# RMSNorm statistics per tile, and merge prefetches issued behind the first chunk's weights

## The chip, the cores and the metric

One Trainium2 chip, all 8 cores. Each core computes one of the eight batch elements with the same program, and the cores exchange nothing. The metric is the device time in microseconds (us) of the slowest core.

## What is computed

One layer of an encoder block on x of 2048 tokens by 1024 features (float32):

```python
x = x + 0.5 * swiglu(rmsnorm(x, g1), w_gate1, w_up1, w_down1)      # FFN 1, inner width 2816
h = rmsnorm(x, g_mix)
q, k, v of three mixers = h @ w_in                                  # columns 0 to 3583
y_mem  = memory_attention(...)       @ w_br_mem                     # 256 memory tokens
y_na   = neighbourhood_attention(...) @ w_br_na                     # windows on a 2-D grid, with bias
y_diff = differential_attention(...) @ w_br_diff                    # two softmax maps, ALiBi
g = sigmoid(h @ w_gate + b_gate)                                    # one gate for each branch
x = x + (g0 * y_na + g1 * y_diff + g2 * y_mem) @ w_out
x = x + 0.5 * swiglu(rmsnorm(x, g2), w_gate2, w_up2, w_down2)      # FFN 2
return rmsnorm(x, g_final)
# rmsnorm(x, g) = x * rsqrt(mean(x * x) + 1e-6) * g
```

## The kernel before

The tokens lie in 16 tiles of 128 (`xs`, float32, in SBUF for the whole run). A norm writes `hT`, the normed tokens transposed, bf16, on which all projections run.

**Order of work.** Load of x, norm 1, FFN 1, norm 2, memory K/V, memory attention, `merge(0)`, neighbourhood attention, `merge(1)`, differential attention, `merge(2)`, output projection, norm 3, FFN 2, final norm and output.

**Queues and waits.** The program is a list of operations in the order in which Python adds them. Each engine runs its own in that order, with waits worked out from declared reads and writes. Three rules of this list matter:

- DMAs wait and are waited for by *stream*, a counter that several DMAs share. Whoever waits for one DMA of a stream waits for all DMAs of it that stand ahead of the waiting operation in the list, not only for the one it needs:

```python
if dop.is_dma:
    key = ("d", dop.stream)
    val = stream_value_before(dop.stream, op.idx)
```

- `P.fence()` makes the next operation of every engine wait for the last operation of each engine and for every stream used so far, by the same rule: a load that is added after the fence, on a stream used before it, counts if it stands ahead of the waiting operation.
- A load into a buffer whose former content came by a DMA of the same stream waits for that stream, so that two loads in a row into old buffers of one stream land one after the other.

SP's queue issues the loads of x, `par` (gains and biases, behind x), `alib` and the outputs. POOL's queue issues all weight loads, and `nabt`, the neighbourhood bias.

**Norm** (`norm_to_hT`, lines 369 to 391). 16 times a Square with row sum on ACT (L371); then one Ln (L358) and one Exp (L360) on 16 columns give `rstd` of all tiles; then for each tile a scaled copy to bf16 on ACT (L378), eight transposes on PE (L383), and a multiplication by the gain from PSUM to `hT` on DVE (L386). Two buffers `hb` and two PSUM banks alternate. It is called three times. The memory stage (L513 to L526) norms its two tiles in another way: the scaled copy is a DVE `tensor_scalar` (L518), and the list has for each tile L518, transposes (L523), L526.

**FFN** (`ffn`). Gate and up matmuls (L423, L428), Silu on ACT (L435), product on DVE (L437), down projection (L444) with the residual addition on DVE (L448), in four groups; the last group's L448 writes the tiles of x one by one. The output projection adds to x with L896.

**Merge** (`merge`, L608). Eight chunks `c` of 128 output columns; each loads a branch weight (`wbrs`) and a gate weight (`wgts`), two buffers each, streams `wm0` and `wm1`, and runs 4 times 4 + 8 matmuls (L623, L628). Ahead of `merge(0)` and `merge(1)` the list has a prefetch for the stage behind: three w_in blocks (`load_win`, L601) and `nabt` or `alib`.

**Tail** (L904 to L919). Squares, one Ln and Exp, then for each tile a DVE multiplication into one of two buffers (L915) and an output DMA, all on the stream `out`.

Of the kernel before, what the change touches and what calls it, by code (L numbers as in the profile page):

```python
# [6 lines left out]
F32 = mybir.dt.float32  # L7
BF16 = mybir.dt.bfloat16
AF = mybir.ActivationFunctionType
ALU = mybir.AluOpType  # L10

S = 2048
D = 1024
NT = 16
# [7 lines left out]
O_NQ, O_NK, O_NV, O_DQ, O_DK, O_DV, O_MQ = 0, 512, 1024, 1536, 2048, 2560, 3072  # L22
# [271 lines left out]
def build_nc():  # L294
# [12 lines left out]
    wbr_d = [din("w_br_mem", [512, D]), din("w_br_na", [512, D]), din("w_br_diff", [512, D])]  # L307
# [5 lines left out]
    alibi_d = din("alibi", [4, 128, ALW])  # L313
    nab_d = din("nab", [8, 21, 128, 128])
    y_d = nc.dram_tensor("y", [S, D], F32, kind="ExternalOutput").ap()

    xs = nc.alloc_sbuf_tensor("xs", [128, NT, D], F32)
# [3 lines left out]
    stat = nc.alloc_sbuf_tensor("stat", [128, 64], F32)  # L321
# [3 lines left out]
    def rv(off, nbytes, dt, pat=None, **kw):  # L325
        assert off % 4 == 0 and nbytes % 4 == 0 and off + nbytes <= RB
        v = R[:, off // 4:(off + nbytes) // 4]
        if dt is not F32:
            v = v.bitcast(dt)
        if pat:  # L330
            v = v.rearrange(pat, **kw)
        return v
# [9 lines left out]
    P = Prog(nc, same_engine_sync=SAME_ENGINE_SYNC)  # L342

    for i in range(4):
        P.dma("sp", lambda e, i=i: e.dma_start(
            out=xs[:, 4 * i:4 * i + 4, :],
# [5 lines left out]
    def wload(dst, src2d, key, stream, pat="(k p) n -> p k n"):  # L352
        P.dma("pool", lambda e: e.dma_start(out=dst, in_=src2d.rearrange(pat, p=128)),
              writes=[key], stream=stream)

    def rstd_ops(ss_ap, out_ap, n, rkeys, wkey, width):
        tmp = stat[:, 48:48 + width]
        P.add("act", lambda e: e.activation(out=tmp, in_=ss_ap, func=AF.Ln, scale=1.0 / n, bias=epsb[:, 0:1]),  # L358
              reads=list(rkeys) + ["epsb"], writes=["stat_tmp"])
        P.add("act", lambda e: e.activation(out=out_ap, in_=tmp, func=AF.Exp, scale=-0.5),  # L360
              reads=["stat_tmp"], writes=[wkey])

    epsb = nc.alloc_sbuf_tensor("epsb", [128, 1], F32)
# [5 lines left out]
    def norm_to_hT(gcol, hb, junk, trpool):  # L369
        for t in range(NT):  # L370
            P.add("act", lambda e, t=t: e.activation(out=junk, in_=xs[:, t, :], func=AF.Square,  # L371
                                                      accum_out=ss[:, t:t + 1]),
                  reads=[("xs", t)], writes=["junk", ("ss", t)])
        rstd_ops(ss, rstd, D, [("ss", t) for t in range(NT)], "rstd", 16)
        for t in range(NT):
            hbt = hb[t % 2]
            hk = ("hb", t % 2)
            P.add("act", lambda e, t=t, hbt=hbt: e.activation(  # L378
                out=hbt, in_=xs[:, t, :], func=AF.Copy, scale=rstd[:, t:t + 1]),
                reads=[("xs", t), "rstd"], writes=[hk])  # L380
            pb, pk = trpool.next()
            for k in range(KD):
                P.add("pe", lambda e, k=k, hbt=hbt, pb=pb: e.transpose(  # L383
                    out=pb[:, k * 128:(k + 1) * 128], in_=hbt[:, k * 128:(k + 1) * 128], identity=identb[:]),
                    reads=[hk, "identb"], writes=[pk])
            P.add("dve", lambda e, t=t, pb=pb: e.tensor_tensor(  # L386
                out=hT[:, :, t * 128:(t + 1) * 128],
                in0=pb[:, 0:1024].rearrange("p (k n) -> p k n", k=KD),
                in1=par[:, gcol:gcol + KD].unsqueeze(2).to_broadcast([128, KD, 128]),
                op=ALU.mult),  # L390
                reads=["par"], writes=[("hT", t), pk])
# [209 lines left out]
    def load_win(cols):  # L601
        s = wctr[0] % 2
        wctr[0] += 1
        for i, c0 in enumerate(cols):
            wload(wsl[s][i], win_d[:, c0:c0 + 128], ("wsl", s, i), "wsl%d" % s)
        return s

    def merge(bi, wbr, first):  # L608
        wbrs = [rv(SB + i * 1024, 1024, BF16, "p (k n) -> p k n", k=4) for i in range(2)]
        wgts = [rv(SB + 2048 + i * 2048, 2048, BF16, "p (k n) -> p k n", k=KD) for i in range(2)]  # L610
        sigs = [rv(SB + 6144 + i * 2048, 2048, F32) for i in range(2)]
        tts = [rv(SB + 24704 + i * 2048, 2048, F32) for i in range(2)]
        gidx = {0: 2, 1: 0, 2: 1}[bi]
        ev = 0
        for c in range(KD):
            sl = c % 2
            wload(wbrs[sl], wbr[:, c * 128:(c + 1) * 128], ("wbr", sl), "wm%d" % sl)
            wload(wgts[sl], wgate_d[:, gidx * 1024 + c * 128:gidx * 1024 + (c + 1) * 128], ("wgt", sl), "wm%d" % sl)
            for n in range(4):
                py, pyk = poolA.next()  # L620
                pg, pgk = poolB.next()
                for k in range(4):
                    P.add("pe", lambda e, k=k, py=py, sl=sl, n=n: e.matmul(  # L623
                        py, lhsT=wbrs[sl][:, k, :], rhs=oT[:, k, n * 512:(n + 1) * 512],
                        start=(k == 0), stop=(k == 3)),
                        reads=[("wbr", sl), ("oT", k, n)], writes=[pyk])
                for k in range(KD):
                    P.add("pe", lambda e, k=k, pg=pg, sl=sl, n=n: e.matmul(  # L628
                        pg, lhsT=wgts[sl][:, k, :], rhs=hT[:, k, n * 512:(n + 1) * 512],
                        start=(k == 0), stop=(k == KD - 1)),  # L630
                        reads=[("wgt", sl)] + [("hT", t) for t in range(4 * n, 4 * n + 4)], writes=[pgk])
                sg = sigs[ev % 2]
                tt = tts[ev % 2]
                sgk, ttk = ("sig", ev % 2), ("tt", ev % 2)
                ev += 1
                bcol = 32 + gidx * 8 + c
                P.add("act", lambda e, sg=sg, pg=pg, bcol=bcol: e.activation(  # L637
                    out=sg, in_=pg, func=AF.Sigmoid, bias=par[:, bcol:bcol + 1]),
                    reads=["par"], writes=[sgk, pgk])
                mslice = mergedT[:, c, n * 512:(n + 1) * 512]  # L640
                if first:
                    P.add("dve", lambda e, sg=sg, py=py, mslice=mslice: e.tensor_tensor(
                        out=mslice, in0=py, in1=sg, op=ALU.mult),
                        reads=[sgk], writes=[("mT", c, n), pyk])
                else:
                    P.add("dve", lambda e, sg=sg, py=py, tt=tt: e.tensor_tensor(
                        out=tt, in0=py, in1=sg, op=ALU.mult), reads=[sgk], writes=[ttk, pyk])
                    P.add("dve", lambda e, tt=tt, mslice=mslice: e.tensor_tensor(
                        out=mslice, in0=tt, in1=mslice, op=ALU.add), reads=[ttk], writes=[("mT", c, n)])

    for h in range(4):
# [19 lines left out]
        def stage_b(u, h=h):  # L671
# [20 lines left out]

        pipeline(units, stage_a, stage_b, 1)
    P.fence()
    na_pre = {0: (load_win([O_NQ, O_NK, O_NV]), True)}
    P.dma("pool", lambda e: e.dma_start(out=nabt, in_=nab_d[0:2].rearrange("h v k q -> k h v q")),
          writes=["nabt"], stream="nab")
    merge(0, wbr_d[0], True)
    P.fence()
    vaugn = vaug[:, :, 0:130].rearrange("p t (h c) -> p t h c", h=2)  # L700
    P.add("dve", lambda e: e.memset(qT[64:128, :], 0.0), writes=[("qT", n) for n in range(4)])
# [79 lines left out]

        pipeline(units, stage_a, stage_b, 1)
    P.fence()
    df_pre = {0: load_win([O_DQ, O_DK, O_DV])}
    P.dma("sp", lambda e: e.dma_start(out=alib, in_=alibi_d[0]), writes=["alib"], stream="alibi")
    merge(1, wbr_d[1], False)
    P.fence()
    vt = vaug[:, :, 0:128]
    tA = rv(SB + 28800, 2048, F32)
# [112 lines left out]
    ffn(w2g, w2u, w2d, "f2")  # L902

    gfin = rv(83968, 4096, F32)  # L904
    outb = [rv(88064 + i * 4096, 4096, F32) for i in range(2)]
    P.dma("sp", lambda e: e.dma_start(out=gfin, in_=gfin_d[:, :]), reads=[("xs", 0)], writes=["gfin"], stream="gfin")
    junk_o = rv(96256, 2048, BF16)
    for t in range(NT):
        P.add("act", lambda e, t=t: e.activation(out=junk_o, in_=xs[:, t, :], func=AF.Square,
                                                  accum_out=ss[:, t:t + 1]),  # L910
              reads=[("xs", t)], writes=["junk", ("ss", t)])
    rstd_ops(ss, rstd, D, [("ss", t) for t in range(NT)], "rstd", 16)
    for t in range(NT):
        ob = outb[t % 2]
        P.add("dve", lambda e, t=t, ob=ob: e.scalar_tensor_tensor(  # L915
            out=ob, in0=xs[:, t, :], scalar=rstd[:, t:t + 1], in1=gfin, op0=ALU.mult, op1=ALU.mult),
            reads=[("xs", t), "rstd", "gfin"], writes=[("ob", t % 2)])
        P.dma("sp", lambda e, t=t, ob=ob: e.dma_start(out=y_d[t * 128:(t + 1) * 128, :], in_=ob),
              reads=[("ob", t % 2)], stream="out")  # L919
    counts = P.emit(final_wait_streams=["out"])  # L920
    return nc, counts

# [39 lines left out]
```

How the kernel before makes its waits and increments, by code:

```python
            def run(engname, eng):  # L209
                for op in per_eng[engname]:
                    wl = waits_of[op.idx]
                    attach = None
                    if ATTACH_WAIT and wl and not op.is_dma:
                        attach = wl[-1]
                        wl = wl[:-1]
                    for key, val in wl:
                        sem = st_sem[key[1]] if key[0] == "d" else eng_sem[key[1]]
                        eng.wait_ge(sem, val)
                    ins = op.fn(eng)
                    if attach is not None:
                        key, val = attach
                        sem = st_sem[key[1]] if key[0] == "d" else eng_sem[key[1]]
                        ins._wait_ge(sem, val)
                    if op.is_dma:
                        ins.then_inc(st_sem[op.stream], 16)
                    elif op.signal:
                        ins.then_inc(eng_sem[op.eng], 1)
                if engname == "sp":
                    for s in final_wait_streams:
                        eng.wait_ge(st_sem[s], stream_count[s])
```

## Time and profile before

| | |
|---|---|
| median of 3 runs | 2493.57 us (2493.24 to 2495.74) |
| profiled execution: its time | 2495.48 us |
| its span, core 5, the slowest | 2493.9 us |
| PE, DVE, ACT, POOL busy | 83%, 40%, 36%, 5% of the span |
| chain that ended last | PE 70%, DVE 12%, ACT 9%, DMA 7% |
| spans of the 8 cores | 2478.9 to 2493.9 us |
| granted TensorE clock, mean | 0.919 to 0.928 of full |

A line such as L386 is a line of the kernel. "Idle before <-releaser" is how long the engine had been idle and what ended it. The granted clock is 1.00 at 2.4 GHz and 0.50 at 1.2 GHz; in the first 70 us it reads 1.00 throughout, although the weight loads of the transposes there take what they take at 0.50 later.

### The profile page before, as it was taken

How to read it: one execution, taken by the hardware profiler on the slowest of the kernel's cores; microseconds unless marked ns; L12 is line 12 of the kernel's file. 1: busy time of each engine (PE TensorE's matmuls, PEld its weight loads, DVE VectorE, ACT ScalarE, POOL GpSimd, SP SyncE). 2: the span in 40 equal slices, each digit the busy share in tenths (PEclk: the TensorE clock that was granted, in tenths of full speed). 3: DMA queues.
4: the chain of work that ended last, by engine and by line, in shares of the span. 5: the costliest groups of instructions: out<-in, count | busy, mean ns of one | idle time of the engine just before them, and what ended most of it. 6: DMA issues, size and time to landing. Idle time of an engine off the chain costs nothing.

```text
span 2493.9 us, 27584 instructions; the slowest of 8 cores (2478.9 to 2493.9 us)
## 1 busy us (share of the span) xinstructions
PE 2063.6 (83%) x11424; PEld 950.3 (38%) x11424; DVE 991.5 (40%) x1576; ACT 896.6 (36%) x1502; POOL 120.3 (5%) x140
## 2 busy tenths in 40 slices
PE   1999999976769999598787787877878599999990
PEld 1444444433324777243232232322334244444430
DVE  1332323262312222255757657577334223232343
ACT  5201010162312566125757757577214210101030
POOL 1000000000011000110000000000100100000000
PEclk9999999977679999799899999999889799999995
DMA  9223221013073342532020000000330632312003
GB/s 216 41 34 43 34 34 18 1 21 48 1 66 32 34 39 24 71 30 22 1 46 0 33 1 1 33 1 1 38 47 1 97 47 34 43 26 34 1 9 135
DMA packets 148780, 89.57 MB, mean 36 GB/s; under 512 B 89776, under 2 KB 137008, under 8 KB 148144
## 3 DMA queue, kind: packets, MB, share of 16 engines
q0 software_dynamic: 143104, 61.12, 21.0%
q1 hardware_dynamic: 5552, 26.70, 3.2%
q8 instruction: 89, 1.46, 0.2%
q14 instruction: 35, 0.29, 0.0%
HBM read 140.54 MB, written 8.39 MB: 60 GB/s over the span
## 4 chain that ended last, share of the span: by engine, by line
PE 70%; DVE 12%; ACT 9%; DMA 7%; issue 2%; POOL 0%; DVEq 0%; SPq 0%; POOLq 0%; ACTq 0%
PE B L444 12%; PE B L423 12%; PE B L428 12%; PE B L628 7%; PE B L560 6%; DVE R L834 5%; ACT R L837 5%; PE B L623 3%; PE B L844 3%; PE B L892 2%; DVE hT L386 2%; DMA xs<-x 2%; PE B L827 2%; DMA y<-R 1%; PE B L847 1%
## 5 line engine op out<-in xcount | busy, mean ns | idle before, releaser
L435 ACT ACTIVATE R<-B 128x512 f32<-128x512 f32 x176 | 105.2, 598 | 777.3 <-PE B L423 777.3
L834 DVE TENSOR_TENSOR R<-B,R 128x512 f32<-128x512 f32 x512 | 346.0, 691 | 50.4 <-PE B L827 40.7
L837 ACT ACTIVATE R<-R 128x512 bf16<-128x512 f32 x512 | 322.7, 631 | 120.2 <-DVE R L834 101.3
L423 PE MATMUL B<-hT,R 128*128 128x512 bf16 x1408 | 334.6, 381 | 26.0 <-DMA R<-ffn_w_up 26.0
L428 PE MATMUL B<-hT,R 128*128 128x512 bf16 x1408 | 332.9, 379 | 0.0
L437 DVE TENSOR_TENSOR R<-B,R 128x512 bf16<-128x512 f32 x176 | 121.7, 692 | 512.7 <-PE B L428 512.7
L444 PE MATMUL B<-R 128*128 128x512 bf16 x1408 | 310.2, 379 | 0.0
L844 PE MATMUL B<-R 128*128 128x512 bf16 x512 | 201.7, 394 | 40.4 <-ACT R L837 21.0
L448 DVE SCALAR_TENSOR_TENSOR xs<-B,xs 128x512 f32<-128x512 f32 x256 | 177.0, 691 | 132.5 <-PE B L444 129.6
L423 PEld LDWEIGHTS B<-hT,R 128*128 128x128 bf16 x1408 | 138.1, 98 | 193.0 <-issue 28.3
L428 PEld LDWEIGHTS B<-hT,R 128*128 128x128 bf16 x1408 | 137.9, 98 | 166.6 <-issue 0.8
L444 PEld LDWEIGHTS B<-R 128*128 128x128 bf16 x1408 | 134.5, 98 | 174.5 <-DVE xs L448 22.7
L827 PE MATMUL B<-R 128*128 128x512 bf16 x512 | 197.7, 389 | 0.0
L847 PE MATMUL B<-R 128*128 128x512 bf16 x512 | 197.0, 385 | 0.0
L628 PE MATMUL B<-hT,R 128*128 128x512 bf16 x768 | 186.1, 386 | 0.0
L560 PE MATMUL B<-hT,R 128*128 128x512 bf16 x640 | 156.6, 409 | 15.4 <-DMA R<-w_in 7.3
L637 ACT ACTIVATE R<-B,par 128x512 f32<-128x512 f32 x96 | 66.1, 689 | 251.3 <-PE B L628 251.3
L623 PE MATMUL B<-R 128*128 128x512 bf16 x384 | 101.5, 388 | 65.0 <-DMA R<-w_gate 65.0
L844 PEld LDWEIGHTS B<-R 128*128 128x128 bf16 x512 | 50.1, 98 | 251.1 <-ACT R L837 239.3
L628 PEld LDWEIGHTS B<-hT,R 128*128 128x128 bf16 x768 | 76.4, 99 | 94.4 <-issue 6.6
L560 PEld LDWEIGHTS B<-hT,R 128*128 128x128 bf16 x640 | 66.2, 105 | 105.8 <-issue 30.0
L383 PE MATMUL B<-identb,R 128*128 128x128 bf16 x384 | 43.8, 285 | 72.4 <-ACT R L378 61.2
(111 smaller groups left out, 1757.1 us busy)
## 6 DMA issues: line engine op xcount, KB each, us to landing
R<-ffn_w_gate POOLq DMA_DIRECT2D x22, 512.0 KB, 5.8
R<-ffn_w_up POOLq DMA_DIRECT2D x22, 512.0 KB, 5.6
R<-ffn_w_down POOLq DMA_DIRECT2D x6, 1536.0 KB, 13.0
xs<-x SPq DMA_DIRECT2D x4, 2048.0 KB, 29.9
y<-R SPq DMA_DIRECT2D x16, 512.0 KB, 2.6
R<-alibi SPq DMA_DIRECT2D x4, 1984.0 KB, 8.1
R<-w_in POOLq DMA_DIRECT2D x28, 256.0 KB, 4.6
R<-w_gate POOLq DMA_DIRECT2D x24, 256.0 KB, 4.3
```

Of the source, the lines that this page charges most:

```text
L423: P.add("pe", lambda e, k=k, pg=pg, sl=sl, cc=cc, n=n: e.matmul(pg, lhsT=wgs[sl][:, k, cc * 128:(cc + 1) * 128], rhs=hT[:, k, n * 512:(n + ...
L428: P.add("pe", lambda e, k=k, pu=pu, sl=sl, cc=cc, n=n: e.matmul(pu, lhsT=wus[sl][:, k, cc * 128:(cc + 1) * 128], rhs=hT[:, k, n * 512:(n + ...
L444: P.add("pe", lambda e, c=c, po=po, t=t, j=j, wd=wd, ncg=ncg: e.matmul(po, lhsT=actT[:, c, t * 128:(t + 1) * 128], rhs=wd[:, c, j * 512:(j ...
L448: P.add("dve", lambda e, po=po, t=t, j=j: e.scalar_tensor_tensor(out=xs[:, t, j * 512:(j + 1) * 512], in0=po, scalar=0.5, in1=xs[:, t, j * ...
L560: P.add("pe", lambda e, k=k, n=n, pb=pb: e.matmul(pb, lhsT=slot_ap[:, k, :], rhs=hT[:, k, n * 512:(n + 1) * 512], start=(k == 0), stop=(k ...
L623: P.add("pe", lambda e, k=k, py=py, sl=sl, n=n: e.matmul(py, lhsT=wbrs[sl][:, k, :], rhs=oT[:, k, n * 512:(n + 1) * 512], start=(k == 0), ...
L628: P.add("pe", lambda e, k=k, pg=pg, sl=sl, n=n: e.matmul(pg, lhsT=wgts[sl][:, k, :], rhs=hT[:, k, n * 512:(n + 1) * 512], start=(k == 0), ...
L827: P.add("pe", lambda e, m=m, kt=kt, n=n, pb=pb: e.matmul(pb, lhsT=kT[:, kt * 128:(kt + 1) * 128], rhs=QAB[m][:, n * 512:(n + 1) * 512], st ...
L834: P.add("dve", lambda e, sp_=sp_, pb=pb, off=off: e.tensor_tensor(out=sp_, in0=pb, in1=alib[:, off:off + 512], op=ALU.add), reads=["alib"] ...
L837: P.add("act", lambda e, sp_=sp_, E=E: e.activation(out=E, in_=sp_, func=AF.Exp), reads=[spk], writes=[ek])
L844: P.add("pe", lambda e, E=E, kt=kt, ob=ob: e.matmul(ob, lhsT=vt[:, kt, :], rhs=E, start=(kt == 0), stop=(kt == NT - 1)), reads=[ek, ("v", ...
L847: P.add("pe", lambda e, E=E, kt=kt, sb=sb: e.matmul(sb, lhsT=onesb, rhs=E, start=(kt == 0), stop=(kt == NT - 1)), reads=[ek, "onesb"], wri ...
```

## The change

- In `norm_to_hT`, Ln and Exp are done for each tile right behind its Square, on one column; the scaled copy moves from ACT to a DVE `tensor_scalar`. The list now has for each tile Square, Ln, Exp, `tensor_scalar`, transposes, L386's multiplication.
- In `merge(0)` and `merge(1)` the prefetch is added through a callback behind the two weight loads of chunk 0 and ahead of the chunk's matmuls.
- In the tail, Ln and Exp are done for each tile, and there are four output buffers for two; the stream `out` stays one.

```diff
--- before.py
+++ after.py
@@ -371,13 +371,18 @@
             P.add("act", lambda e, t=t: e.activation(out=junk, in_=xs[:, t, :], func=AF.Square,
                                                       accum_out=ss[:, t:t + 1]),
                   reads=[("xs", t)], writes=["junk", ("ss", t)])
-        rstd_ops(ss, rstd, D, [("ss", t) for t in range(NT)], "rstd", 16)
-        for t in range(NT):
+            tmp1 = stat[:, 48 + t:49 + t]
+            P.add("act", lambda e, t=t, tmp1=tmp1: e.activation(out=tmp1, in_=ss[:, t:t + 1], func=AF.Ln,
+                                                                scale=1.0 / D, bias=epsb[:, 0:1]),
+                  reads=[("ss", t), "epsb"], writes=[("lnt", t)])
+            P.add("act", lambda e, t=t, tmp1=tmp1: e.activation(out=rstd[:, t:t + 1], in_=tmp1, func=AF.Exp,
+                                                                scale=-0.5),
+                  reads=[("lnt", t)], writes=[("rstd", t)])
             hbt = hb[t % 2]
             hk = ("hb", t % 2)
-            P.add("act", lambda e, t=t, hbt=hbt: e.activation(
-                out=hbt, in_=xs[:, t, :], func=AF.Copy, scale=rstd[:, t:t + 1]),
-                reads=[("xs", t), "rstd"], writes=[hk])
+            P.add("dve", lambda e, t=t, hbt=hbt: e.tensor_scalar(
+                out=hbt, in0=xs[:, t, :], scalar1=rstd[:, t:t + 1], scalar2=None, op0=ALU.mult),
+                reads=[("xs", t), ("rstd", t)], writes=[hk])
             pb, pk = trpool.next()
             for k in range(KD):
                 P.add("pe", lambda e, k=k, hbt=hbt, pb=pb: e.transpose(
@@ -605,7 +610,7 @@
             wload(wsl[s][i], win_d[:, c0:c0 + 128], ("wsl", s, i), "wsl%d" % s)
         return s
 
-    def merge(bi, wbr, first):
+    def merge(bi, wbr, first, after_first=None):
         wbrs = [rv(SB + i * 1024, 1024, BF16, "p (k n) -> p k n", k=4) for i in range(2)]
         wgts = [rv(SB + 2048 + i * 2048, 2048, BF16, "p (k n) -> p k n", k=KD) for i in range(2)]
         sigs = [rv(SB + 6144 + i * 2048, 2048, F32) for i in range(2)]
@@ -616,6 +621,8 @@
             sl = c % 2
             wload(wbrs[sl], wbr[:, c * 128:(c + 1) * 128], ("wbr", sl), "wm%d" % sl)
             wload(wgts[sl], wgate_d[:, gidx * 1024 + c * 128:gidx * 1024 + (c + 1) * 128], ("wgt", sl), "wm%d" % sl)
+            if c == 0 and after_first is not None:
+                after_first()
             for n in range(4):
                 py, pyk = poolA.next()
                 pg, pgk = poolB.next()
@@ -692,10 +699,13 @@
 
         pipeline(units, stage_a, stage_b, 1)
     P.fence()
-    na_pre = {0: (load_win([O_NQ, O_NK, O_NV]), True)}
-    P.dma("pool", lambda e: e.dma_start(out=nabt, in_=nab_d[0:2].rearrange("h v k q -> k h v q")),
-          writes=["nabt"], stream="nab")
-    merge(0, wbr_d[0], True)
+    na_pre = {}
+
+    def pre_na():
+        na_pre[0] = (load_win([O_NQ, O_NK, O_NV]), True)
+        P.dma("pool", lambda e: e.dma_start(out=nabt, in_=nab_d[0:2].rearrange("h v k q -> k h v q")),
+              writes=["nabt"], stream="nab")
+    merge(0, wbr_d[0], True, after_first=pre_na)
     P.fence()
     vaugn = vaug[:, :, 0:130].rearrange("p t (h c) -> p t h c", h=2)
     P.add("dve", lambda e: e.memset(qT[64:128, :], 0.0), writes=[("qT", n) for n in range(4)])
@@ -781,9 +791,12 @@
 
         pipeline(units, stage_a, stage_b, 1)
     P.fence()
-    df_pre = {0: load_win([O_DQ, O_DK, O_DV])}
-    P.dma("sp", lambda e: e.dma_start(out=alib, in_=alibi_d[0]), writes=["alib"], stream="alibi")
-    merge(1, wbr_d[1], False)
+    df_pre = {}
+
+    def pre_df():
+        df_pre[0] = load_win([O_DQ, O_DK, O_DV])
+        P.dma("sp", lambda e: e.dma_start(out=alib, in_=alibi_d[0]), writes=["alib"], stream="alibi")
+    merge(1, wbr_d[1], False, after_first=pre_df)
     P.fence()
     vt = vaug[:, :, 0:128]
     tA = rv(SB + 28800, 2048, F32)
@@ -902,21 +915,25 @@
     ffn(w2g, w2u, w2d, "f2")
 
     gfin = rv(83968, 4096, F32)
-    outb = [rv(88064 + i * 4096, 4096, F32) for i in range(2)]
+    outb = [rv(88064 + i * 4096, 4096, F32) for i in range(4)]
     P.dma("sp", lambda e: e.dma_start(out=gfin, in_=gfin_d[:, :]), reads=[("xs", 0)], writes=["gfin"], stream="gfin")
-    junk_o = rv(96256, 2048, BF16)
+    junk_o = rv(104448, 2048, BF16)
     for t in range(NT):
         P.add("act", lambda e, t=t: e.activation(out=junk_o, in_=xs[:, t, :], func=AF.Square,
                                                   accum_out=ss[:, t:t + 1]),
               reads=[("xs", t)], writes=["junk", ("ss", t)])
-    rstd_ops(ss, rstd, D, [("ss", t) for t in range(NT)], "rstd", 16)
-    for t in range(NT):
-        ob = outb[t % 2]
+        tmp1 = stat[:, 48 + t:49 + t]
+        P.add("act", lambda e, t=t, tmp1=tmp1: e.activation(out=tmp1, in_=ss[:, t:t + 1], func=AF.Ln,
+                                                            scale=1.0 / D, bias=epsb[:, 0:1]),
+              reads=[("ss", t), "epsb"], writes=[("lnt", t)])
+        P.add("act", lambda e, t=t, tmp1=tmp1: e.activation(out=rstd[:, t:t + 1], in_=tmp1, func=AF.Exp, scale=-0.5),
+              reads=[("lnt", t)], writes=[("rstd", t)])
+        ob = outb[t % 4]
         P.add("dve", lambda e, t=t, ob=ob: e.scalar_tensor_tensor(
             out=ob, in0=xs[:, t, :], scalar=rstd[:, t:t + 1], in1=gfin, op0=ALU.mult, op1=ALU.mult),
-            reads=[("xs", t), "rstd", "gfin"], writes=[("ob", t % 2)])
+            reads=[("xs", t), ("rstd", t), "gfin"], writes=[("ob", t % 4)])
         P.dma("sp", lambda e, t=t, ob=ob: e.dma_start(out=y_d[t * 128:(t + 1) * 128, :], in_=ob),
-              reads=[("ob", t % 2)], stream="out")
+              reads=[("ob", t % 4)], stream="out")
     counts = P.emit(final_wait_streams=["out"])
     return nc, counts
```

## Rows read from the trace of the kernel before

**Rows 1.** Windows, core 5: busy (x instructions), granted clock, DMA share, GB/s.
```profile
69.50:528.40 458.90, 458.83 (x2114) 205.06 (x2112) 150.15 (x217) 70.18 (x119) 15.58 (x18) 1.00 0.19 25
```

**Rows 2.** Timeline, first norm: start, busy (us), engine, line, count, [idle before <-releaser].
```profile
44.33 1.06 ACT L371 ACTIVATE R<-xs 128x1024 bf16<-128x1024 f32 x1 [2.86 <-DMA xs<-x]
...
52.13 18.84 DVE L386 TENSOR_TENSOR hT<-B,par 128x1024 bf16<-128x1024 bf16 x16 [50.94 <-PE B L383]
...
69.50 2.24 PE L423 MATMUL B<-hT,R 128*128 128x512 bf16 x8
```

**Rows 3.** View of the tile par, opening 80 us: its load.
```profile
L349 SPq DMA_DIRECT2D par<-params x1: 12902/12902/12902, 9.4 to 9.4; - x1
...
DMA to landing us min/median/max: 36.1/36.1/36.1
```

**Rows 4.** Timeline, memory stage, both tiles (engine and line as above).
```profile
563.08 0.20 ACT L360 ACTIVATE stat<-stat 128x2 f32<-128x2 f32 x1
563.32 0.75 DVE L518 TENSOR_SCALAR R<-R,stat 128x1024 bf16<-128x1024 f32 x1 [8.80 <-ACT stat L360]
...
564.13 1.03 PE L523 MATMUL B<-identb,R 128*128 128x128 bf16 x8 [12.07 <-DVE R L518]
565.20 1.23 DVE L526 TENSOR_TENSOR R<-B,par 128x1024 bf16<-128x1024 bf16 x1 [1.13 <-PE B L523]
566.34 0.74 DVE L518 TENSOR_SCALAR R<-R,stat 128x1024 bf16<-128x1024 f32 x1
```

**Rows 5.** Timeline, end of FFN1 and second norm.
```profile
528.43 0.69 DVE L448 SCALAR_TENSOR_TENSOR xs<-B,xs 128x512 f32<-128x512 f32 x1 [0.41 <-PE B L444]
...
532.21 4.46 ACT L378 ACTIVATE R<-xs,stat 128x1024 bf16<-128x1024 f32 x4
...
534.49 18.83 DVE L386 TENSOR_TENSOR hT<-B,par 128x1024 bf16<-128x1024 bf16 x16 [5.36 <-PE B L383]
```

**Rows 6.** Timeline, third norm.
```profile
1918.72 0.69 DVE L896 TENSOR_TENSOR xs<-B,xs 128x512 f32<-128x512 f32 x1 [1.10 <-PE B L892]
...
1924.77 18.28 DVE L386 TENSOR_TENSOR hT<-B,par 128x1024 bf16<-128x1024 bf16 x16 [5.36 <-PE B L383]
...
1929.54 0.62 PE L383 MATMUL B<-identb,R 128*128 128x128 bf16 x8 [0.51 <-DVE hT L386]
```

**Rows 7.** Window in the memory attention (columns as in rows 1).
```profile
604.00:607.00 3.00, 2.44 (x13) 1.27 (x11) 1.66 (x8) 1.49 (x3) 0.00 (x0) 0.50 0.02 5
```

**Rows 8.** Chain that ended last, first merge: start us, us, what.
```profile
687.61 20.06 DMA R<-w_gate
...
707.80 1.86 PE B L623 x4
...
720.33 0.86 PE B L623 x4
```

**Rows 9.** Window behind the first merge's loads (columns as rows 1).
```profile
709.00:712.00 3.00, 3.00 (x9) 1.07 (x8) 0.00 (x0) 0.00 (x0) 0.00 (x0) 0.52 0.05 4
```

**Rows 10.** Chain that ended last, around the second merge.
```profile
1001.27 4.41 DMA R<-w_in
...
1012.40 5.26 DMA R<-w_br_na
...
1018.19 9.08 DMA R<-w_gate
...
1027.41 1.87 PE B L623 x4
```

**Rows 11.** Timeline, tail; between its last two rows lie 12 alike.
```profile
2428.10 0.69 DVE L448 SCALAR_TENSOR_TENSOR xs<-B,xs 128x512 f32<-128x512 f32 x1 [0.41 <-PE B L444]
...
2431.95 2.48 DVE L915 SCALAR_TENSOR_TENSOR R<-xs,stat,R 128x1024 f32<-128x1024 f32 x2 [3.17 <-ACT stat L360]
...
2437.34 1.28 DVE L915 SCALAR_TENSOR_TENSOR R<-xs,stat,R 128x1024 f32<-128x1024 f32 x1 [2.91 <-DMA y<-R]
...
2489.65 1.28 DVE L915 SCALAR_TENSOR_TENSOR R<-xs,stat,R 128x1024 f32<-128x1024 f32 x1 [2.73 <-DMA y<-R]
```

## The prediction

> **What bounds the kernel now.** I read the cores' spans first: they lie within 15 us and their mean clocks within 0.01, so nothing local to one core needs explaining. The windows by stage come next. In FFN 1 TensorE is busy 458.83 of 458.90 us at full clock [rows 1]; where matmuls run back to back the change has nothing to win. It touches only the places where TensorE stands idle: three norms, the starts of two merges, the tail. So I read the timelines of those.
>
> In norm 1 the last group of x lets its Squares start at 44.33; then L386 fills DVE without a gap, 16 in 18.84 us, 1.18 each, and the FFN starts at 69.50 [rows 2]. Norms 2 and 3 have a gap of 5.36 us on DVE behind the last residual addition (last Square, Ln, Exp, first scaled copy, first transposes), and then the same run of 16 [rows 5, 6]. Of such a norm only that gap is latency; the rest is DVE's own rate.
>
> **The norms, and the order on DVE.** The change starts each tile's statistics earlier, which can take out the gap, and it puts the scaled copy on DVE. The list then has for DVE: copy 0, multiplication 0, copy 1, multiplication 1. Multiplication 0 waits for transposes that wait for copy 0. If DVE keeps the order of its list, it stands still during each tile's transposes, and `hb`'s two buffers don't help.
>
> The memory stage has just this order, for two tiles [rows 4]. At 563.28 rstd of both tiles is there. Copy 0 starts at 563.32 (0.75 us), the transposes at 564.13 (1.03), multiplication 0 at 565.20 after 1.13 us of idle DVE (1.23), and copy 1 only at 566.34, although its input had been ready for 3 us. DVE does not take copy 1 into the gap. One tile costs 0.81 + 1.07 + 1.14 = 3.02 us against 1.18 today.
>
> - *Norm 1.* Copy 0 could start at some 16 us, but multiplication 0 also reads `par`. `par` is queued behind all of x; its DMA starts at 9.4 and lands 36.1 us later, at 45.5 [rows 3]. DVE sits in multiplication 0 until then, with copy 1 behind it, so the work that the early groups of x could have allowed does not happen. Multiplication 15 starts at 45.5 + 15 × 3.02 = 90.8. Today it starts one instruction ahead of 52.13 + 18.84, at 69.75 [rows 2]. Loss 21.05 us; the FFN's first matmul is held by tile 15's transposes in both.
> - *Norm 2.* Every L448 stands ahead of copy 0 on DVE, so the norm can't overlap FFN 1. Copy 0 starts right behind the last one, at 529.16; the last multiplication ends 15 × 3.02 + 3.11 later (0.81 + 1.07 + 1.23), at 577.6. Today it ends at 534.49 + 18.83 = 553.32 [rows 5]. Loss 24.2; less 0.4, because the first transposes come before TensorE has cooled: 23.8.
> - *Norm 3.* By the same sum from 1919.44: end 1967.85, today 1943.05 [rows 6]. Loss 24.8, less 0.4: 24.4. The fence behind it makes FFN 2's weight loads wait for the last multiplication, so all of it counts.
>
> Sum of the norms: 69.3 us lost. ACT's extra work, a Ln and an Exp on one column per tile (Exp took 0.20 on two columns [rows 4]), is hidden: statistics are needed every 3.02 us, and one tile's Square takes 1.06 [rows 2].
>
> The price that is not shown is a tile's period at the other clock. In norm 3 eight transposes took 0.62 us once the clock had risen, in the memory stage 1.03 [rows 6, 4]: 2.60 against 3.02. I take 3.02. In the memory attention a window with TensorE busy 2.44 of 3.00 us stands at 0.50, 1.2 GHz [rows 7]; the new norm keeps it busy for a third of the time or less.
>
> **The merges.** Today chunk 0's gate weight waits 20.06 us, behind three w_in blocks and `nabt`; the first matmul is at 707.80, chunk 1's first at 720.33 [rows 8]. Afterwards chunk 0's weights go first, but chunk 1's now stand where the last loads of the queue stand today, behind `nabt`. Everything had landed by 709 [rows 9], and the change reorders the queue without shortening it, so chunk 1 starts at about 709.2. Chunk 0's 12.5 us fit ahead of that, even though its first matmul still waits for w_in: the prefetch stands ahead of that matmul in the list, on a stream that the fence counts. Gain 720.33 − 709.2 = 11 us; 9 if TensorE cools in the pause between the chunks.
>
> `merge(1)` has old buffers, so loads of one stream land one after the other. Today four landings follow each other: w_in (4.41), w_in, w_br (5.26), w_gate (9.08, beside the `alib` load), from 1001.27 to 1027.41 [rows 10]. Afterwards: w_br, then three w_in, which the first matmul still waits for; w_gate lands beside the first of them. `alib` waits for w_in in both and moves behind chunk 0. I take about 5.2 + 0.9 (issue of w_gate) + 5.5 + 5.1 + 4.8 = 21.5: start at 1022.8, gain 4.6, with bounds of zero (four landings remain four) and 6.5 (all at 4.9).
>
> **The tail.** Ln, Exp and the last Square leave the path: L915 starts behind the last L448, at 2428.83 instead of 2431.95 [rows 11]. The four buffers give less than they seem to: L915 of tile 4 waits for the stream `out` up to its own place in the list, thus for tiles 0 to 3, that of tile 5 for tile 4 as well. Today's rows show it with two buffers: L915 waits each time for the DMA just issued, and 13 steps from 2437.34 to 2489.65 give 4.02 us each. Afterwards tiles 0 to 3 start 1.24 apart, tile 4 another 4.15 behind tile 3 (2437.34 − 2433.19), and eleven steps of 4.02 follow: tile 15 starts at 2428.83 + 3.72 + 4.15 + 44.26 = 2480.96, against 2489.65. Gain 8.7 us.
>
> **Sum.** 69.3 − 11 − 4.6 − 8.7 = +45.0 us. On the profiled execution: 2495.48 + 45 = 2540.5. The median of the runs lies 1.9 us lower: 2538.6, about 2539. A measurement tells 0.2%, 5 us, from no change.
>
> **The rivals.** *The clock stays up.* TensorE comes out of L444 and L892 at full clock and might keep it through norms 2 and 3: 0.42 us less for 30 tiles, 13 us: 2526. For it: norm 3 rose to full clock half-way through. Against it: there eight transposes filled half of each period, here they fill a quarter. Chance 0.12. The Trainium skill, TensorE: Matmul & The Clock Gate, Part 1, has the slow level as the default that activity lifts; by that rule, with the little activity here, it would be 2539, and the trace agrees with its 0.50 at 2.44 of 3.00 us busy.
>
> *DVE's busy time decides, not its waits.* If copy t+1 ran during the transposes of tile t, a tile would cost 0.81 + 1.14 = 1.95 us. The norms lose 45 × period − 65.8 us (from the three sums above), thus 22, and the whole comes to −2.3: 2491. The point from which it decides is a period of 2.00: below it the kernel is not slower. The second copy of rows 4 speaks against it. Chance 0.05, of which I give 0.02 to the same and 0.03 to faster, since larger gains of the merges tip it. The Trainium skill, ScalarE: Activation LUTs, Rules for kernel authors, says to put multiplications on VectorE, not ScalarE. For the single instruction the trace agrees, 0.75 us against 1.12 for L378 [rows 4, 5], and by that rule alone a norm would be 16 × 0.37 = 6 us shorter; it counts a price, not the place in the order.
>
> *The merges give nothing*, because chunk 0 still waits for everything in front of it, `nabt` included: +15.6, 2554. `nabt`'s stream is new at that fence, so it should not count. Chance 0.06.
>
> *The output buffers are freed one by one.* Then tiles leave at DVE's 1.28 or at what the DMAs carry, and the tail gains some 20 more: 2519. The constant wait for the last DMA speaks against it. Chance 0.05.
>
> The forecast keeps 0.72. The range 2522 to 2553 holds it with the clock's rival, and most of the spread of the merges; what is left out is the second rival, the fourth and half of the third. Slower 0.95, same 0.02, faster 0.03.
>
> **What would show it.** In the profile after: a DVE idle gap of some 1.1 us ahead of each L386 in all three norms, releaser PE, and a period near 3.0; FFN 1's first matmul near 90.5; the first L386 of norm 1 at 45.5, waiting for `par`; norms 2 and 3 of about 48 us behind the last residual addition; `merge(0)`'s chunk 1 waiting for its own gate weight; in the tail four L915 in a row and then steps of 4.0. I am wrong if L386 runs without such gaps, if norm 1 gets through its early tiles while x still loads, or if the first matmul of either merge starts where it starts today.

## The result, and the profile after

The changed kernel takes 1.0193 times as long as the kernel before, 95% interval 1.0178 to 1.0208: slower by some 2%, which is 48 us on the median of 2493.57, or 2541.7. Its runs took 2539 to 2543 us, and the prediction was 2539. (In many executions of either kernel the cores of one die or both ran at a lower clock and up to some 320 us longer; ratios, and all times given here, leave them out.)

All rows here are of one profiled execution of the changed kernel that took 2539.57 us (44.1 more than that of before). Its cores span 2524.0 to 2538.0 us at mean clocks of 0.918 to 0.922; core 1 is the slowest, and the rows below are its own where no other is named.

Norm 1, timeline (start, busy, engine, line, count, idle time before and what ended it). L371 is the Square, L383 the copy (now on DVE), L388 the transposes, L391 the multiplication, L428 the FFN's first matmul.

```profile
47.00 1.22 DVE L391 TENSOR_TENSOR hT<-B,par 128x1024 bf16<-128x1024 bf16 x1 [30.61 <-DMA par<-params]
...
48.14 0.74 DVE L383 TENSOR_SCALAR R<-xs,stat 128x1024 bf16<-128x1024 f32 x1
...
48.94 1.03 PE L388 MATMUL B<-identb,R 128*128 128x128 bf16 x8 [31.39 <-DVE R L383]
...
89.19 1.23 DVE L391 TENSOR_TENSOR hT<-B,par 128x1024 bf16<-128x1024 bf16 x1 [1.13 <-PE B L388]
...
91.95 3.59 PE L428 MATMUL B<-hT,R 128*128 128x512 bf16 x8
```

Set beside [rows 2]: the first multiplication stands 30.61 us behind copy 0, waiting for `par`, and copy 1 starts only behind it. From there each tile costs (89.19 − 47.00) / 14 = 3.01 us, where [rows 2] have 18.84 us for 16 in one run. Each multiplication has 1.13 us of idle DVE ahead of it, which TensorE ends.

Norm 2 has the same shape (timeline of the end of FFN 1 and the norm; compare [rows 5]):

```profile
552.36 0.69 DVE L453 SCALAR_TENSOR_TENSOR xs<-B,xs 128x512 f32<-128x512 f32 x1 [0.41 <-PE B L449]
...
552.97 0.74 DVE L383 TENSOR_SCALAR R<-xs,stat 128x1024 bf16<-128x1024 f32 x1
...
553.77 0.62 PE L388 MATMUL B<-identb,R 128*128 128x128 bf16 x8 [1.51 <-DVE R L383]
...
554.42 1.23 DVE L391 TENSOR_TENSOR hT<-B,par 128x1024 bf16<-128x1024 bf16 x1 [0.71 <-PE B L388]
...
556.37 1.03 PE L388 MATMUL B<-identb,R 128*128 128x128 bf16 x8 [1.98 <-DVE R L383]
557.44 1.22 DVE L391 TENSOR_TENSOR hT<-B,par 128x1024 bf16<-128x1024 bf16 x1 [1.13 <-PE B L388]
...
599.62 1.22 DVE L391 TENSOR_TENSOR hT<-B,par 128x1024 bf16<-128x1024 bf16 x1 [1.13 <-PE B L388]
```

The gap of 5.36 us behind the last L448 in [rows 5] is gone: copy 0 follows the residual addition at once. But 48.48 us lie between 552.36 and the end of the last multiplication, where there were 24.89. Only the first tile's transposes take 0.62 us; those of the second take 1.03. The windows of that stretch give the clock (columns as in [rows 1]):

```profile
553.90:556.00 2.10, 0.49 (x8) 0.31 (x6) 1.58 (x2) 0.83 (x4) 0.00 (x0) 1.00 0.00 0
556.00:600.80 44.80, 15.51 (x120) 11.55 (x120) 27.88 (x31) 0.00 (x0) 0.00 (x0) 0.50 0.00 1
```

So TensorE falls to 0.50, 1.2 GHz, after one tile, and then is busy 15.51 of 44.80 us. The view of L391 sums up the three norms: 47 of 48 multiplications waited for the transposes, 1.10 us each; one waited for `par`.

```profile
L391 DVE TENSOR_TENSOR hT<-B,par x48: 1224/1225/1225, 47.0 to 1993.7; 128x1024 bf16<-128x1024 bf16 x48
...
  PE B L388: 51.8, 47
  DMA par<-params: 30.6, 1
```

`merge(0)`, timeline of core 1 and then of core 0: POOL's issues, and the first matmuls (L630) of chunks 0 and 1 (four L630 groups each).

```profile
725.55 0.75 POOL L353 DMA_DIRECT2D R<-w_br_mem  x1 [60.61 <-ACT R L590]
...
741.80 1.89 PE L630 MATMUL B<-R 128*128 128x512 bf16 x4 [17.43 <-DMA R<-w_in]
...
754.89 1.03 PE L630 MATMUL B<-R 128*128 128x512 bf16 x4
```

```profile
731.66 1.89 PE L630 MATMUL B<-R 128*128 128x512 bf16 x4 [12.17 <-DMA R<-w_in]
...
746.40 1.02 PE L630 MATMUL B<-R 128*128 128x512 bf16 x4 [1.81 <-DMA R<-w_gate]
```

Chunk 0 still waits for w_in, as [rows 8] had it wait for its gate weight, but less long. On core 1 chunk 0 comes so late that chunk 1 has no wait left to show; on core 0 chunk 1 waits 1.81 us for its own gate weight. In `merge(1)` the chain that ended last now runs through four landings, w_br and three w_in, and not through the gate weight of [rows 10]:

```profile
1035.95 3.35 DMA R<-w_br_na
...
1040.70 5.14 DMA R<-w_in
...
1051.82 5.45 DMA R<-w_in
1057.32 1.89 PE B L630 x4
```

The tail (timeline; compare [rows 11]): four multiplications in a row, the fifth 7.96 us behind the first, then 11 steps, each up to a landing of y, that end with the last start at 2533.73: 4.06 us each.

```profile
2480.53 0.69 DVE L453 SCALAR_TENSOR_TENSOR xs<-B,xs 128x512 f32<-128x512 f32 x1 [0.41 <-PE B L449]
...
2481.14 4.86 DVE L932 SCALAR_TENSOR_TENSOR R<-xs,stat,R 128x1024 f32<-128x1024 f32 x4
...
2489.10 1.28 DVE L932 SCALAR_TENSOR_TENSOR R<-xs,stat,R 128x1024 f32<-128x1024 f32 x1 [3.10 <-DMA y<-R]
2493.22 1.28 DVE L932 SCALAR_TENSOR_TENSOR R<-xs,stat,R 128x1024 f32<-128x1024 f32 x1 [2.83 <-DMA y<-R]
```

These stretches, read on all eight cores of both profiled executions, means (us):

| stretch | before | after | difference | predicted |
|---|---|---|---|---|
| norm 1: span's start to FFN 1's first matmul | 69.71 | 90.38 | +20.7 | +21.05 |
| norm 2: end of last residual addition to end of last multiplication | 23.91 | 47.70 | +23.8 | +23.8 |
| norm 3: the same | 24.04 | 47.49 | +23.45 | +24.4 |
| `merge(0)`: POOL's first issue to chunk 1's first matmul | 37.90 | 27.54 | −10.4 | −11 |
| `merge(1)`: POOL's first issue to the first matmul | 25.55 | 21.50 | −4.05 | −4.6 |
| tail: end of last residual addition to end of last multiplication | 62.04 | 53.55 | −8.5 | −8.7 |
| sum | | | +45.0 | +45.0 |

The mean span of the eight cores grew by 43.4 us, from 2486.9 to 2530.3; 1.6 us lie elsewhere.

### The profile page after: what moved, and what is told of

It reads as the page before. It is cut to its first block, busy times and chain, and to the rows that moved or that the text cites. A ratio compares the mean times of both kernels' runs of the same rounds, so it can differ in the third digit from the quotient of the medians.

```text
span 2704.5 us, 27627 instructions; the slowest of 8 cores (2669.1 to 2704.5 us)
## 1 busy us (share of the span) xinstructions
PE 2240.5 (83%) x11424; PEld 1008.7 (37%) x11424; DVE 1027.6 (38%) x1624; ACT 872.2 (32%) x1574; POOL 120.2 (4%) x140
## 4 chain that ended last, share of the span: by engine, by line
PE 74%; DVE 11%; ACT 6%; DMA 6%; issue 2%; SPq 0%; POOL 0%; DVEq 0%; POOLq 0%; ACTq 0%
PE B L428 13%; PE B L449 12%; PE B L433 12%; PE B L635 7%; PE B L565 6%; DVE R L847 4%; PE B L630 4%; ACT R L850 3%; PE B L857 3%; PE B L840 2%; DVE hT L391 2%; PE B L905 2%; PE B L860 2%; PE B L388 2%; PE B L755 1%
## 5 line engine op out<-in xcount | busy, mean ns | idle before, releaser
L428 PE MATMUL B<-hT,R 128*128 128x512 bf16 x1408 | 367.6, 409 | 25.4 <-DMA R<-ffn_w_up 25.4
L433 PE MATMUL B<-hT,R 128*128 128x512 bf16 x1408 | 364.5, 406 | 0.0
L449 PE MATMUL B<-R 128*128 128x512 bf16 x1408 | 340.6, 408 | 0.0
L857 PE MATMUL B<-R 128*128 128x512 bf16 x512 | 207.2, 405 | 35.9 <-ACT R L850 21.3
L428 PEld LDWEIGHTS B<-hT,R 128*128 128x128 bf16 x1408 | 145.6, 104 | 216.8 <-issue 130.6
L433 PEld LDWEIGHTS B<-hT,R 128*128 128x128 bf16 x1408 | 145.1, 103 | 190.3 <-issue 102.8
L449 PEld LDWEIGHTS B<-R 128*128 128x128 bf16 x1408 | 142.4, 103 | 196.9 <-issue 98.7
L635 PE MATMUL B<-hT,R 128*128 128x512 bf16 x768 | 210.2, 424 | 0.0
L840 PE MATMUL B<-R 128*128 128x512 bf16 x512 | 203.7, 401 | 0.0
L860 PE MATMUL B<-R 128*128 128x512 bf16 x512 | 203.4, 397 | 0.0
L565 PE MATMUL B<-hT,R 128*128 128x512 bf16 x640 | 172.6, 440 | 13.5 <-DMA R<-w_in 6.8
L388 PE MATMUL B<-identb,R 128*128 128x128 bf16 x384 | 48.8, 307 | 137.2 <-DVE R L383 137.2
L630 PE MATMUL B<-R 128*128 128x512 bf16 x384 | 114.0, 426 | 50.6 <-DMA R<-w_in 39.7
L857 PEld LDWEIGHTS B<-R 128*128 128x128 bf16 x512 | 50.1, 98 | 250.5 <-ACT R L850 239.2
L635 PEld LDWEIGHTS B<-hT,R 128*128 128x128 bf16 x768 | 81.8, 107 | 112.2 <-issue 82.9
L565 PEld LDWEIGHTS B<-hT,R 128*128 128x128 bf16 x640 | 69.8, 110 | 115.7 <-issue 84.9
```

Of the source, the lines that this page charges most:

```text
L428: P.add("pe", lambda e, k=k, pg=pg, sl=sl, cc=cc, n=n: e.matmul(pg, lhsT=wgs[sl][:, k, cc * 128:(cc + 1) * 128], rhs=hT[:, k, n * 512:(n + ...
L433: P.add("pe", lambda e, k=k, pu=pu, sl=sl, cc=cc, n=n: e.matmul(pu, lhsT=wus[sl][:, k, cc * 128:(cc + 1) * 128], rhs=hT[:, k, n * 512:(n + ...
L449: P.add("pe", lambda e, c=c, po=po, t=t, j=j, wd=wd, ncg=ncg: e.matmul(po, lhsT=actT[:, c, t * 128:(t + 1) * 128], rhs=wd[:, c, j * 512:(j ...
L565: P.add("pe", lambda e, k=k, n=n, pb=pb: e.matmul(pb, lhsT=slot_ap[:, k, :], rhs=hT[:, k, n * 512:(n + 1) * 512], start=(k == 0), stop=(k ...
L630: P.add("pe", lambda e, k=k, py=py, sl=sl, n=n: e.matmul(py, lhsT=wbrs[sl][:, k, :], rhs=oT[:, k, n * 512:(n + 1) * 512], start=(k == 0), ...
L635: P.add("pe", lambda e, k=k, pg=pg, sl=sl, n=n: e.matmul(pg, lhsT=wgts[sl][:, k, :], rhs=hT[:, k, n * 512:(n + 1) * 512], start=(k == 0), ...
```

## The experiments

The theory is that of the prediction: DVE takes its list in order and stands still during each tile's transposes; `par` holds norm 1; the streams' counters set the merges and the tail. Its rivals say that DVE's busy time or the clock decides, or that the merges or the tail behave otherwise. In the diffs `<` is the changed kernel.

**The changed kernel again**, for the rows above.

> The changed kernel itself, for a profile in which no core's clock is lowered. Theory (DVE keeps its list's order and stands still during each tile's transposes): a time of about 2539 to 2542 us; in all three norms a period of 3.0 us per tile with about 1.1 us of idle DVE ahead of each multiplication; the first matmul of FFN 1 near 90.5 us; chunk 0 of the first merge waiting for w_in and chunk 1 for its gate weight. Rival (the transposes run at full clock in norms 2 and 3): there a period of 2.6 us.

2539.57 us; its rows are those above.

**One part at a time.** Three kernels with one part of the change each: the norms' (L371 to L396 new), the merges' (`after_first`), the tail's (L918 to L936 new); the rest as before. The merges' one, for example, has in the norm:

```diff
...
---
>         rstd_ops(ss, rstd, D, [("ss", t) for t in range(NT)], "rstd", 16)
>         for t in range(NT):
...
<             P.add("dve", lambda e, t=t, hbt=hbt: e.tensor_scalar(
...
---
>             P.add("act", lambda e, t=t, hbt=hbt: e.activation(
...
```

> Only the norms' part of the change; merges and tail as before. Theory: +69 us against the kernel before (21 + 24 + 24), a ratio of about 1.028. Rival (DVE's busy time decides, 1.95 us per tile): +22 us, 1.009. Rival (full clock in norms 2 and 3): +57 us, 1.023.

> Only the prefetches moved behind chunk 0's weights; norms and tail as before. Theory: -15.6 us (first merge 11, second 4.6), a ratio of about 0.994. Rival (the first matmul still waits for everything that was in front of it): 0 us, 1.000. Rival (the whole wait of the first matmuls is gone): -25 us or more, 0.990.

> Only the tail's part of the change; norms and merges as before. Theory (a tile waits for all output DMAs ahead of it in the list): -8.7 us, a ratio of about 0.9965, four multiplications in a row and then steps of 4.0 us. Rival (each buffer is freed by its own DMA): -28 us or more, 0.989, no steps of 4.0 us.

The norms alone: 1.0281 (1.0257 to 1.0306), +70 us for 68 in the table. The tail alone: 0.9972 (0.9958 to 0.9985), −7.0. For the merges alone there is one time, 2476.25 us beside 2494.34 (the median of before in the same batch, 2492.5 to 2497.97): some −18, a single reading without an interval. Its trace says less: chunk 1 of `merge(0)` starts 27.8 us behind POOL's first issue and the first matmul of `merge(1)` 20.8 (means of the cores), which against the kernel before is −10.1 and −4.75, −15 in all. By difference the merges are 48 − 70 + 7 = −15 too. So the loss is the norms', and it is larger than the whole.

**The order on DVE.** Copy t + 1 is put ahead of multiplication t; same instructions, same engines.

```diff
...
<             P.add("dve", lambda e, t=t, pb=pb: e.tensor_tensor(
...
---
>             if prev is not None:
>                 mult(*prev)
>             prev = (t, pb, pk)
>         mult(*prev)
```

> The changed kernel with another order of DVE's list in the norms: copy t+1 stands ahead of multiplication t. Same instructions, same buffers. Theory (the order of the list made the transposes count): a period of 1.95 us per tile, norms shorter by 16 us each, some 49 us under the changed kernel, about 2492, ratio to before about 0.999. Rival (the multiply on DVE is slow beside other traffic, or another wait holds the norm): the period stays near 3.0, about 2540.

0.9985 (0.9956 to 1.0013): 52 us of the changed kernel's time are gone, with not an instruction fewer (its times spread from 2483 to 2511 us). Timeline of norm 1 behind the landing of `par` (L391 is the copy here, L371 the multiplication, L396 the transposes):

```profile
47.16 0.74 DVE L391 TENSOR_SCALAR R<-xs,stat 128x1024 bf16<-128x1024 f32 x1
...
47.82 1.22 DVE L371 TENSOR_TENSOR hT<-B,par 128x1024 bf16<-128x1024 bf16 x1
...
48.96 0.74 DVE L391 TENSOR_SCALAR R<-xs,stat 128x1024 bf16<-128x1024 f32 x1
...
49.62 1.22 DVE L371 TENSOR_TENSOR hT<-B,par 128x1024 bf16<-128x1024 bf16 x1
...
49.76 1.04 PE L396 MATMUL B<-identb,R 128*128 128x128 bf16 x8 [0.76 <-DVE R L391]
```

The view of the multiplications lists what DVE waited for ahead of them:

```profile
L371 DVE TENSOR_TENSOR hT<-B,par x48: 1212/1216/1226, 46.0 to 1943.4; 128x1024 bf16<-128x1024 bf16 x48
...
  DMA par<-params: 28.2, 1
```

In none of the three norms does one wait for TensorE any more, though the transposes here still take 1.04 us, as they do at 0.50 in norm 2: their length doesn't matter in this order. The period is 1.80 us (49.62 − 47.82), less than the 1.95 that the rival of the prediction was priced with, since a multiplication starts 0.66 us behind its copy's start and not 0.81.

**The copy back on ACT**, behind all statistics, which stay per tile.

```diff
>         for t in range(NT):
<             P.add("dve", lambda e, t=t, hbt=hbt: e.tensor_scalar(
...
---
>             P.add("act", lambda e, t=t, hbt=hbt: e.activation(
>                 out=hbt, in_=xs[:, t, :], func=AF.Copy, scale=rstd[:, t:t + 1]),
```

> The changed kernel with the scaled copy back on ACT, behind all statistics; the statistics stay per tile. Theory: a period of 1.2 us, norms as before less the table load of 1.3 us in norms 2 and 3, so that merges and tail show alone: about 2466 to 2469, ratio 0.989. Rival (the Ln and Exp per tile cost by themselves): 2480 or more.

0.9909 (0.9885 to 0.9933), 71 us below the changed kernel: all that the norms had lost. Norm 2 (DVE's timeline):

```profile
533.70 2.35 DVE L392 TENSOR_TENSOR hT<-B,par 128x1024 bf16<-128x1024 bf16 x2 [3.49 <-PE B L389]
536.26 16.48 DVE L392 TENSOR_TENSOR hT<-B,par 128x1024 bf16<-128x1024 bf16 x14 [0.21 <-PE B L389]
```

16 multiplications in 19.04 us again, as the 18.83 of [rows 5], and the gap ahead of them is 3.49 us for 5.36. Most of these 1.87 us is a table load, which in the kernel before stands between the last Square and the Ln, and here comes during FFN 1, at 505.47; some 0.4 are the first transposes, which take 0.62 us here and 1.03 there. From the kernel before:

```profile
530.33 1.28 ACT L358 ACT_TABLE_LOAD   x1
```

For one instruction the trace agrees with the Trainium skill (ScalarE: Activation LUTs, Rules for kernel authors), which sends multiplications to VectorE: 0.74 us against ACT's 1.12 of [rows 5]. Here the slower engine gave the faster norm, because the copy on ACT runs beside the multiplication on DVE.

**`par` ahead of x.** Its DMA is issued first on SP's queue.

```diff
343a344
>     P.dma("sp", lambda e: e.dma_start(out=par[:], in_=par_d[:, :]), writes=["par"], stream="par")
349d349
<     P.dma("sp", lambda e: e.dma_start(out=par[:], in_=par_d[:, :]), writes=["par"], stream="par")
```

> The changed kernel with the load of par ahead of the loads of x on the same queue. Theory (norm 1 stood still until par landed): the first multiplication starts near 17 us instead of 46, FFN 1's first matmul near 65 instead of 91, some 26 us under the changed kernel, about 2515, ratio 1.009. Rival (norm 1 is bound by x and the rate of tiles alone): 2541, ratio 1.019.

1.0096 (1.0079 to 1.0114), 24 us less. Timeline of norm 1:

```profile
19.27 1.22 DVE L391 TENSOR_TENSOR hT<-B,par 128x1024 bf16<-128x1024 bf16 x1 [1.27 <-PE B L388]
...
22.28 1.23 DVE L391 TENSOR_TENSOR hT<-B,par 128x1024 bf16<-128x1024 bf16 x1 [1.13 <-PE B L388]
```

The multiplications start with the first tiles, in the same steps of 3.01 us, and FFN 1 starts at 64.97 on that core, ahead of the 69.50 of [rows 2]. So the slow steps made norm 1 lose only because the wait for `par` put all 16 of them behind the load of x.

**A stream for each output buffer.**

```diff
<               reads=[("ob", t % 4)], stream="out")
...
---
>               reads=[("ob", t % 4)], stream="out%d" % (t % 4))
...
```

> The changed kernel with a stream of its own for each of the four output buffers. Theory (a tile waited for all output DMAs ahead of it): no more steps of 4.0 us in the tail, a tile every 1.3 to 1.9 us, 20 to 28 us under the changed kernel, 2513 to 2521, ratio 1.008 to 1.011. Rival (the DMAs' own rate set the 4.0 us): 2541, ratio 1.019.

1.0064 (1.0044 to 1.0084), 32 us less, more than expected. The tail (timeline), then its DMA view (GB/s in 40 slices of 2480 to 2508 us, and the issues):

```profile
2483.68 8.45 DVE L932 SCALAR_TENSOR_TENSOR R<-xs,stat,R 128x1024 f32<-128x1024 f32 x7
...
2492.32 2.64 DVE L932 SCALAR_TENSOR_TENSOR R<-xs,stat,R 128x1024 f32<-128x1024 f32 x2 [0.18 <-DMA y<-R]
...
2500.70 3.73 DVE L932 SCALAR_TENSOR_TENSOR R<-xs,stat,R 128x1024 f32<-128x1024 f32 x3 [0.46 <-DMA y<-R]
```

```profile
GB/s 0 0 0 0 0 0 0 0 257 404 433 380 404 433 375 357 375 369 357 345 357 369 357 398 421 427 398 421 415 427 410 433 410 427 416 421 416 427 146 12
...
y<-R SPq DMA_DIRECT2D x16, 512.0 KB, 3.8
```

16 multiplications in 20.75 us (2483.68 to 2504.43), and the waits for a landing have shrunk to 0.2 to 0.5 us: the four buffers now do what they seem to. So the shared counter held the changed kernel's tail, not what the DMAs can carry.

**The prefetch behind chunk 0's matmuls**: the call moves behind the loop over `n`. POOL's order of issue in `merge(0)` stays, but for the fence chunk 0 no longer stands behind the prefetch.

```diff
624,625d623
<             if c == 0 and after_first is not None:
<                 after_first()
656a655,656
>             if c == 0 and after_first is not None:
>                 after_first()
```

> The changed kernel with the prefetch behind chunk 0's matmuls in the list; the queue of POOL issues the same loads in the same order. Theory (the first matmul of a merge waited for w_in because of the fence's rule, not for its own weights): the first matmul of the first merge 9 us behind POOL's first issue instead of 16, that of the second 11 us instead of 21; chunk 1 then waits for its own weights, and 4 to 8 us remain, about 2534, ratio 1.016. Rival (chunk 0's own weights land no sooner): first matmuls as in the changed kernel, 2541, ratio 1.019.

1.0179 (1.0161 to 1.0197), no difference from the changed kernel that can be told; the expected 7 us did not come. Timeline of `merge(0)`, core 5:

```profile
729.55 1.89 PE L628 MATMUL B<-R 128*128 128x512 bf16 x4 [7.42 <-DMA R<-w_gate]
...
752.64 1.87 PE L628 MATMUL B<-R 128*128 128x512 bf16 x4 [11.13 <-DMA R<-w_gate]
```

Chunk 0 waits for its own weight alone, mean of the cores 8.15 us behind the first issue instead of 14.0. Chunk 1 starts at 28.3 (27.5 in the changed kernel), and behind the pause it runs slower (its first group takes 1.87 us here): its second group, L628 here and L630 there, is at 32.7 for 30.1. In `merge(1)` that second group comes 0.7 us earlier (35.7 for 36.45). So the fence rule held chunk 0, as predicted, but what decides `merge(0)` is the landing of chunk 1's weights behind the prefetch.

**The prefetch behind chunk 1's loads.**

```diff
<             if c == 0 and after_first is not None:
---
>             if c == 1 and after_first is not None:
```

> The changed kernel with the prefetch behind the loads of chunk 1 instead of chunk 0. Theory: neither chunk waits for the prefetch; first merge some 10 us, second some 10 us shorter than in the changed kernel, about 2521, ratio 1.011. Rival (chunk 2's weights now come late behind the prefetch and give it back): 2535 or more, ratio 1.016.

1.0141 (1.0119 to 1.0163), 13 us less; between the two expectations. Timeline of `merge(0)`, core 6, chunks 0, 1 and 2:

```profile
735.47 1.89 PE L630 MATMUL B<-R 128*128 128x512 bf16 x4 [10.77 <-DMA R<-w_gate]
...
747.29 1.03 PE L630 MATMUL B<-R 128*128 128x512 bf16 x4
...
760.93 1.02 PE L630 MATMUL B<-R 128*128 128x512 bf16 x4 [3.11 <-DMA R<-w_gate]
```

Chunks 0 and 1 now run through; the wait has gone to chunk 2, whose gate weight lands behind the prefetch. On the mean of the cores chunk 2 starts 4.1 us earlier than in the changed kernel in `merge(0)` (33.8 for 37.9) and 7.1 in `merge(1)` (37.1 for 44.2), and loses a part again to its slower first groups: by the last groups 3.3 and 4.9 us are left. These 8 are also what the mean span of the cores lost (8.4); the 13 rest on two times.

**All together:** copy t + 1 ahead and `par` first in norm 1, copies on ACT in norms 2 and 3, prefetch behind chunk 1's loads, a stream for each output buffer.

```diff
...
462c498
<     norm_to_hT(0, hb_f, junk_f, trp)
---
>     norm_ahead(0, hb_f, junk_f, trp)
624c660
<             if c == 0 and after_first is not None:
---
>             if c == 1 and after_first is not None:
...
```

> All that the runs so far point to: norm 1 with par first and copy t+1 ahead of multiplication t on DVE; norms 2 and 3 with per-tile statistics and the copy on ACT; prefetch behind chunk 1's loads; a stream for each output buffer. Theory, from stages, against the kernel before: norm 1 -15, norms 2 and 3 -3, merges -33, tail -40, in all -91 us: about 2402, ratio 0.963. Rival (FFN 1's weights land too late for an earlier start, or chunk 2 waits behind the prefetch): -70 us, ratio 0.972.

0.9696 (0.9635 to 0.9758): faster than both kernels; its times are 2410 to 2414 us and one of 2441, and the middle of them lies some 10 above the expectation. FFN 1 starts at 52.8 to 55.7 us on the eight cores, 14 to 17 earlier than the 69.7 of before. On the mean of the cores norm 1 gives 15.5 us, norms 2 and 3 together 2.8 and the tail 41.2, as expected; the merges give 12.2 and 9.0 by their last groups where 33 had been expected, and there the missing time is: the rival on chunk 2 holds in part.

## Why the prediction was right, step by step

- *The order on DVE* was right, and is shown from three sides: the gaps of 1.10 us in 47 of 48 cases, the loss of 70 us with the norms' part alone, and its return by order alone (−52) or by another engine (−71).
- *Norm 1:* 21.05 predicted, 20.7 measured. That `par` makes the loss is shown by its move to the front (−24). On core 1 it landed 1.5 us later than the 45.5 taken from before.
- *Norms 2 and 3:* 23.8 and 24.4 predicted, 23.8 and 23.45 measured; the level of the clock was the one taken (1.03 us for a tile's transposes from the second or third tile on). Of the 0.95 in norm 3, 0.4 lie in the kernel before, 24.04 on the mean of the cores and 23.64 on the one that was read, and 0.5 in the changed one, 47.49 for 48.0: on six of eight cores two tiles' transposes, not one, came before the clock fell.
- *`merge(0)`:* −11 predicted, −10.4 measured. The size held, not the picture: chunk 0's w_in came at 10.9 to 17.3 us behind the first issue and was expected in time for chunk 1's weights; on four of eight cores it comes so late that chunk 1 starts without a wait of its own, and on the others chunk 1 waits 1.6 to 2.3 us.
- *`merge(1)`:* −4.6 and −4.05. This total held by luck: from issue to issue, and then to the first matmul, core 1 has 3.9, 0.9, 5.7, 5.4 and 5.5 us where 5.2, 0.9, 5.5, 5.1 and 4.8 had been taken. The values taken for w_in stand in no row ([rows 10] have 4.41); w_br came sooner, w_in later. *Tail:* −8.7 and −8.5; the step between the landings grew from 4.02 to some 4.06 us.
- *The rivals.* The clock stayed up for one or two tiles, not for a norm. What the prediction held in its favour was misread: in norm 3 of the kernel before, core 5's transposes were at 0.62 us from the fourth of 16 tiles on, not from half-way, and on four of the eight cores none ever was. Its other row, 0.50 with TensorE busy 2.44 of 3.00 us [rows 7], is of another stage, and shows the lower level without showing what raises it. DVE's busy time does not decide in the given order; in the order that the copy-ahead kernel has it does, at 1.80 us a tile, and that kernel came out where this rival had been priced, at −3.7 us for −2.3. The output buffers are not freed one by one; where they are, it is worth 32 us, not the some 20 that the rival had. The merges did give.

That the sum of the stretches came out at exactly 45.0 is partly luck: the terms missed by 0 to 0.95 us each, in both directions, and the misses cancel.

## What to carry to other kernels

Before an instruction moves to another engine because it is cheaper there, write down that engine's list: if a producer and a consumer of the same tile stand in it one behind the other, with a third engine between them, each tile pays the whole round trip, and buffers don't help; put the next tile's producer ahead of this tile's consumer, or leave the two on different engines. Whoever waits on a counter shared by several transfers waits for all that stand ahead, so here more buffers gave little until each had a counter of its own. A load moved out of the way goes in front of something else: follow the queue until a consumer has slack.

## What the runs showed that was not expected

With one output DMA in flight at a time, 512 KB leave in each step of 4.06 us, 129 GB/s, and DVE waits 2.8 us of it. With four streams each takes 3.8 us from issue to landing (2.7 in the changed kernel), but together they move 345 to 433 GB/s through the tail, and DVE, at 1.3 us a tile, sets its length. The start of a merge differs much between the cores of one execution (chunk 0 of `merge(0)` in the changed kernel at 10.9 to 17.3 us behind POOL's first issue, chunk 1 at 25.5 to 30.3), so one core's rows were a poor measure of that term: 8.6 us on core 1, 10.4 on the mean.
